# RMS norms summed by token columns, with the embedding projection placed around the norm ahead of gate/up and the context norm behind the value projection

### Which function is being tuned?

```python
def rmsnorm(x, g):
    return x * lax.rsqrt(mean(x * x, axis=-1, keepdims=True) + EPS) * g

# first block (u, y_conv, y_ret: input projection, convolution, retention)
y = concat(y_conv, y_ret) @ w_out
x = x + rmsnorm(y, mix_post_norm)                      # post1
h = rmsnorm(x, ffn_pre_norm)                           # fpre1
f = (silu(h @ w_gate) * (h @ w_up)) @ w_down
x = x + rmsnorm(f, ffn_post_norm)                      # fpost1
e = sigmoid(x @ w_ple_gate) * (p @ w_ple_proj)         # embedding gate, embedding projection
x = x + rmsnorm(e, ple_post_norm)                      # ple1
# second block, layer 0 on latent and context tokens, layer 1 on latent tokens
h = h + g_m * attention(modulate(rmsnorm(h), ...))     # m0 (context: c0), m1
h = h + g_f * swiglu(modulate(rmsnorm(h), ...))        # f0, f1
out = rmsnorm(h, norm_final)                           # final
```

### What does the change do?

Sums over features are now taken per token column: the squares are the stationary operand and one column of ones the moving one, so the sums of 128 tokens land in one column of 128 partitions. Root and reciprocal work on as many columns as there are blocks of 128 tokens, and TensorE spreads each column over all partitions by a transpose of its broadcast into PSUM, from where VectorE reads it while scaling. ScalarE squares the stage's output (from PSUM, or from the residual), VectorE adds the squares up, and the last pair's squares go to TensorE without being added. The embedding projection's weights are loaded ahead of gate/up: its first of four pairs of tiles runs between `post1` and `fpre1`, the other three behind `fpre1`; ScalarE takes its results. The context norm's sums run behind the value projection of the first block, and the low parts for the embedding gate are taken between the residual additions.

```diff
-PHASES = [("in_u", 4), ("in_f", 6), ("in_v", 2), ("out", 4), ("gu", 22), ("dn", 12), ("pp", 1), ("pg", 4)]
+PHASES = [("in_u", 4), ("in_f", 6), ("in_v", 2), ("out", 4), ("pp", 1), ("gu", 22), ("dn", 12), ("pg", 4)]
...
+SPREAD = ["pre1", "post1", "fpre1", "fpost1", "ple1", "m0", "f0", "m1", "f1", "final"]
 SUMMED = {"post1": "out", "fpost1": "dn", "ple1": "pg", "f0": "wo0", "m1": "dn0", "f1": "wo1", "final": "dn1"}
-NORMS = ["pre1", "post1", "fpre1", "fpost1", "c0", "ple1", "m0", "f0", "m1", "f1", "final"]
+NORMS = ["pre1", "c0", "post1", "fpre1", "fpost1", "ple1", "m0", "f0", "m1", "f1", "final"]
...
+        rstd_ps, sums_ps, acc_ps = ps[:, 4, :], ps[:, 7, 0:NT // P], ps[:, 7, SEQ:NT]
...
+                act.wait_ge(S("sum_ready"), NORMS.index(name) + 1)
+                nc.scalar.activation(rcol[:, t0 // P:n // P], sums(name)[:, t0 // P:n // P], ACT.Sqrt, scale=1.0 / D,
+                                     bias=eps[:, 0:1]).then_inc(S("root_ready"), 1)
+            def square_pair(ph, name, n, p, src=None):
+                m = list(SUMMED).index(name)
+                new = square_sums(name, n)[0]
+                if p:
+                    act.wait_ge(S("acc_ready"), 3 * m + p)
+                if src is None:
+                    pair_done(act, ph, 0, p)
+                    src = pair_banks(p % 2, n)
+                elif n == NT and p == 3:
+                    for o in range(2):
+                        if o == 0:
+                            act.wait_ge(S("tile_ready"), 1 + (name == "m1"))
+                        else:
+                            act.wait_ge(bank_free, ph.pair0 + p + 3)
+                        nc.scalar.activation(new[:, o, :], src[:, 2 * p + o, 0:n], ACT.Square).then_inc(S("sq_new"), 1)
+                    return
+                else:
+                    act.wait_ge(bank_free, ph.pair0 + p + 3)
+                    src = src[:, 2 * p:2 * p + 2, 0:n]
+                nc.scalar.activation(new, src, ACT.Square).then_inc(S("sq_new"), 2)
+            def stream_summed(ph, name, n, src=None):
+                for j in range(ph.steps):
+                    high_step(ph, 0, j)
+                    if name == "post1" and j == 0:
+                        act.wait_ge(S("p_in"), 16)
+                        nc.scalar.activation(pth[:], ptf[:], ACT.Copy).then_inc(S("p_hi"), 1)
+                    if j and j % ph.per_pair == 0:
+                        square_pair(ph, name, n, j // ph.per_pair - 1, src)
+                if name == "post1":
+                    high_step(PH["pp"], 0, 0)
                 preload(ACT.Sqrt)
-                act.wait_ge(S("sum_ready"), NORMS.index(name) + 1)
-                nc.scalar.activation(rstd[:, t0:n], ps[:, 4, t0:n], ACT.Sqrt, scale=1.0 / D, bias=eps[:, 0:1])\
-                    .then_inc(S("root_ready"), 1)
+                square_pair(ph, name, n, 3, src)
+                root(name, n)
...
+            def take_pp(pair):
+                if pair < 3:
+                    act.wait_ge(S("pp_ready"), pair + 1)
+                else:
+                    act.wait_ge(units_done, PP0 + 2 + SLOTS)
+                nc.scalar.activation(ppo[:, 2 * pair:2 * pair + 2, :],
+                                     ps[:, PP_BANKS[pair], :].rearrange("p (a b) -> p a b", a=2), ACT.Copy).then_inc(S("pp_taken"), 1)
+            stream_summed(PH["out"], "post1", SEQ)
+            take_pp(0)
             norm("fpre1", h, SEQ, 0)
-            split("xr_ready", KT, y, SEQ, par_ap("ffn_pre"))
+            split("xr_ready", KT, y, SEQ, par_ap("ffn_pre"), {2: take_pp, 4: take_pp})
+            take_pp(3)
...
-            stream_only(PH["dn"])
-            act.wait_ge(bank_free, PH["pp"].pair0 + 2)
-            act.dma_start(ptf[:], pin).then_inc(S("p_in"), 16)
-            root("fpost1", SEQ)
-            act.wait_ge(S("ctx_in"), 16)
-            norm("c0", h, NT, t0=SEQ)
-            act.wait_ge(S("p_in"), 16)
-            nc.scalar.activation(pth[:], ptf[:], ACT.Copy).then_inc(S("p_hi"), 1)
-            high_step(PH["pp"], 0, 0)
+            stream_summed(PH["dn"], "fpost1", SEQ)
...
+            for p in range(4):
+                high_step(ph, 0, p)
+                if p:
+                    square_pair(ph, "ple1", SEQ, p - 1, ppo)
+                pair_done(act, ph, 0, p)
+                nc.scalar.activation(pair_banks(p % 2, SEQ), pair_banks(p % 2, SEQ), ACT.Sigmoid).then_inc(S("sigm_ready"), 1)
+            square_pair(ph, "ple1", SEQ, 3, ppo)
+            preload(ACT.Sqrt)
...
+                tokens_ = range(t0 // P, n // P)
+                def column(part, first, last):
+                    for t in tokens_:
+                        mm = nc.tensor.matmul(sums(name)[:, t:t + 1], part[:, t * P:t * P + P], ones[:, 0:1],
+                                              start=first and t == tokens_[0], stop=last, skip_group_check=True)
+                    return mm
                 if name in SUMMED:
-                    pe.wait_ge(S("acc_ready"), 9 * list(SUMMED).index(name) + 9)
-                    mm = nc.tensor.matmul(ps[:, 4, 0:n], ones[:], square_sums(name, n)[1], start=True, stop=True)
+                    s_ = list(SUMMED).index(name)
+                    new, acc = square_sums(name, n)
+                    pe.wait_ge(S("acc_ready"), 3 * s_ + 3)
+                    column(acc, True, False)
+                    for o in range(2):
+                        pe.wait_ge(S("sq_new"), 8 * s_ + 7 + o)
+                        mm = column(new[:, o, :], False, o == 1)
                 else:
                     tiles = sum(KT for other in NORMS[:m] if other not in SUMMED)
                     for k in range(KT):
                         pe.wait_ge(S("sq_ready"), tiles + k + 1)
-                        mm = nc.tensor.matmul(ps[:, 4, t0:n], ones[:], sq[:, k, t0:n], start=k == 0, stop=k == KT - 1)
+                        mm = column(sq[:, k, :], k == 0, k == KT - 1)
                 mm.then_inc(S("sum_ready"), 1)
+                if name in SPREAD:
+                    pe.wait_ge(S("rcol_ready"), m + 1)
+                    for t in range(4 if name == "m0" else n // P):
+                        mm = nc.tensor.transpose(rstd_ps[:, t * P:t * P + P], rcol[:, t:t + 1].to_broadcast([P, P]), ident[:])
+                    mm.then_inc(S("rstd_ready"), 1)
...
+            norm_sum("c0", NT, SEQ)
...
+            def project_p(pair):
+                b = PP_BANKS[pair]
+                for o in range(2 * pair, 2 * pair + 2):
+                    c = slice(o % 2 * SEQ, o % 2 * SEQ + SEQ)
+                    for k in range(2):
+                        mm = three(ps[:, b, c], flat[k][0][:, o * P:o * P + P], flat[k][1][:, o * P:o * P + P],
+                                   pth[:, k, :], ptl[:, k, :], k == 0 and o % 2 == 0, k == 1)
+                if pair < 3:
+                    mm.then_inc(S("pp_ready"), 1)
+                else:
+                    mm.then_inc(units_done, 2)
             norm_sum("post1", SEQ)
+            slots = [unit_ready(PH["pp"], 0, 0, half) for half in range(2)]
+            flat = [(wh[:, s, :, :].rearrange("p a b -> p (a b)"), wl[:, s, :, :].rearrange("p a b -> p (a b)")) for s in slots]
+            pe.wait_ge(S("p_lo"), 1)
+            project_p(0)
             norm_sum("fpre1", SEQ)
+            project_p(1)
+            pe.wait_ge(S("pp_taken"), 1)
+            project_p(2)
+            project_p(3)
+            pe.wait_ge(S("pp_taken"), 3)
...
-            norm_sum("c0", NT, SEQ)
-            ph = PH["pp"]
-            pe.wait_ge(S("p_lo"), 1)
-            slots = [unit_ready(ph, 0, 0, half) for half in range(2)]
-            flat = [(wh[:, s, :, :].rearrange("p a b -> p (a b)"), wl[:, s, :, :].rearrange("p a b -> p (a b)")) for s in slots]
-            for pair in range(4):
-                pe.wait_ge(bank_free, ph.pair0 + pair + 1)
-                for o in range(2 * pair, 2 * pair + 2):
-                    for k in range(2):
-                        mm = three(tile_bank(pair % 2, o % 2, SEQ), flat[k][0][:, o * P:o * P + P],
-                                   flat[k][1][:, o * P:o * P + P], pth[:, k, :], ptl[:, k, :], k == 0 and o % 2 == 0, k == 1)
-                if pair < 3:
-                    mm.then_inc(S("pp_ready"), 1)
-            mm.then_inc(units_done, 2)
...
-                link(V.reciprocal(rstd[:, t0:n], rstd[:, t0:n]))
+                V.reciprocal(rcol[:, t0 // P:n // P], rcol[:, t0 // P:n // P]).then_inc(S("rcol_ready"), 1)
+                if name in SPREAD:
+                    dve.wait_ge(S("rstd_ready"), SPREAD.index(name) + 1)
...
-                    V.tensor_tensor(y[:, k, 0:n], src[:, k, 0:n], rstd[:, 0:n], ALU.mult).then_inc(S("xr_ready"), 1)
+                    V.tensor_tensor(y[:, k, 0:n], src[:, k, 0:n], rstd_ps[:, 0:n], ALU.mult).then_inc(S("xr_ready"), 1)
...
+                def add_and_low(k):
+                    if k < KT:
+                        add(k)
+                    if k >= 2:
```

(152 more changed lines are left out.)

49 lines of the change are left out of this document (19 added, 30 removed).

### What does the profiler show before the change?

The page is one execution under the profiler, slowest core; times in us unless marked ns, Lnnn a source line. Parts: engine busy times, 40 slices in busy tenths (PEclk is TensorE's granted clock), DMA queues, the critical chain, the costliest instruction groups (busy, mean ns, idle before and its releaser), DMA issues.

```text
span 1540.8 us, 25514 instructions
## 1 busy us (share of the span) xinstructions
PE 1392.1 (90%) x8734; PEld 1234.1 (80%) x8734; DVE 819.4 (53%) x1380; ACT 590.9 (38%) x938; POOL 806.3 (52%) x370
## 2 busy tenths in 40 slices
PE   5977899997789999696999999999699898799996
PEld 5976799996667878474788888888499877799996
DVE  5887755688843544736555556353504263711144
ACT  6434544444333434523332323222321264444442
POOL 3775488894535453140434444544174122588894
PEclk8998899998899999897999999999799998899998
DMA  7643377784322222010655554534094101355562
GB/s 278 228 131 137 123 273 274 277 308 144 116 67 71 83 69 83 14 55 28 224 184 191 190 215 169 203 137 177 25 258 116 41 2 54 109 179 179 187 205 95
DMA packets 82163, 227.16 MB, mean 147 GB/s; under 512 B 23872, under 2 KB 29248, under 8 KB 81856
## 3 DMA queue, kind: packets, MB, share of 16 engines
q1 hardware_dynamic: 81664, 224.91, 43.3%
q10 hardware_dynamic: 448, 1.57, 0.5%
HBM read 222.26 MB, written 1.05 MB: 145 GB/s over the span
## 4 chain that ended last, share of the span: by engine, by line
PE 43%; issue 33%; POOL 15%; DVE 6%; ACT 1%; DMA 1%; SPq 1%; POOLq 0%; DVEq 0%; ACTq 0%
POOL wl L475 14%; PE ps L859 11%; PE ps L860 11%; PE ps L861 11%; PE ps L902 1%; PE ps L901 1%; PE ps L900 1%; PE ps L1123 1%; PE ps L1137 1%; PE ps L1049 1%; PE ps L1075 1%; DVE rstd L1182 1%; PE ps L1115 1%; SPq L375 1%; DVE sq L1300 1%
## 5 line engine op out<-in xcount | busy, mean ns | idle before, releaser
L475 POOL TENSOR_TENSOR wl<-raw,wh 128x1024 fp32r<-128x1024 f32 x310 | 751.5, 2444 | 642.6 <-ACT wh L548 642.1
L859 PE MATMUL ps<-xh,wh 128*128 128x256 f32 (+1 forms) x1728 | 569.6, 330 | 53.5 <-DVE xl L1219 27.2
L860 PE MATMUL ps<-xl,wh 128*128 128x256 f32 (+1 forms) x1728 | 562.2, 325 | 0.0
L861 PE MATMUL ps<-xh,wl 128*128 128x256 f32 (+1 forms) x1728 | 561.8, 325 | 0.0
L548 ACT ACTIVATE wh<-raw 128x1024 fp32r<-128x1024 f32 x310 | 319.4, 1054 | 329.1 <-PE ps L861 211.1
L859 PEld LDWEIGHTS ps<-xh,wh 128*128 128x128 f32 x1728 | 336.2, 195 | 97.4 <-issue 55.5
L861 PEld LDWEIGHTS ps<-xh,wl 128*128 128x128 f32 x1728 | 336.7, 195 | 24.8
L860 PEld LDWEIGHTS ps<-xl,wh 128*128 128x128 f32 x1728 | 336.9, 195 | 23.2
L861 PE MATMUL ps<-fh,wl 128*128 128x256 f32 (+1 forms) x528 | 169.7, 321 | 0.0
L860 PE MATMUL ps<-fl,wh 128*128 128x256 f32 (+1 forms) x528 | 169.0, 320 | 0.0
L859 PE MATMUL ps<-fh,wh 128*128 128x256 f32 (+1 forms) x528 | 167.7, 318 | 0.0
(11 more groups left out here) (188 smaller groups left out, 1639.9 us busy)
## 6 DMA issues: line engine op xcount, KB each, us to landing
raw<-wall SPq DMA_DIRECT2D x310, 512.0 KB, 3.9
ada_late<-wada SPq DMA_DIRECT2D x56, 512.0 KB, 3.3
ada<-wada SPq DMA_DIRECT2D x40, 512.0 KB, 3.5
bias<-rpb SPq DMA_DIRECT2D x16, 256.0 KB, 7.7
h<-xin SPq DMA_DIRECT2D x2, 1024.0 KB, 7.1
sww<-qk SPq DMA_DIRECT2D x32, 64.0 KB, 2.0
csb<-cond SPq DMA_DIRECT2D x1, 1024.0 KB, 8.1
sw<-u ACTq DMA_DIRECT2D x2, 512.0 KB, 6.7
```

The costliest lines, as they stand in the source:

```text
L475: nc.gpsimd.tensor_tensor(wl[:, slot, :, :], raw[:, slot, :, :], wh[:, slot, :, :].bitcast(F32), ALU.subtract).then_inc(lo_ready, 1)
L859: nc.tensor.matmul(o, wa, xa, start=start, stop=False, skip_group_check=True)
L860: nc.tensor.matmul(o, wa, xb, start=False, stop=False, skip_group_check=True)
L861: return nc.tensor.matmul(o, wb, xa, start=False, stop=stop, skip_group_check=True)
```

### What were the times without the change?

| What | Value |
|---|---|
| time, median of 3 runs | 1538.76 us (1537.3 to 1539.34) |
| profiled execution's own time | 1542.9 us |
| span of the profiled execution | 1540.8 us |
| TensorE matmul busy | 1392.1 us (90%), 8734 rows |
| VectorE busy | 819.4 us (53%) |
| ScalarE busy | 590.9 us (38%) |
| GpSimd busy | 806.3 us (52%) |
| mean granted TensorE clock | 0.947 |
| DMA | 227.16 MB, mean 147 GB/s |

### What happened to the run time?

Faster: a run takes 1.7% less time than it did.

The changed kernel took 1511.33 us (median of 4 runs, 1510.12 to 1514.93) against 1538.03 us before (median of 4 runs, 1534.23 to 1539.34): 26.7 us less. The ratio of the means is 0.9834 with a 95% interval of 0.9812 to 0.9855, so the gain is 1.7%: clear of the spread, and under 2%. The profiled execution took 1510.12 us with a span of 1508.3 us, 32.5 us under the span before. Of these 32.5 some 6 are spread between executions: the one profiled before took 1542.9 us, 4.9 over its median, and this one 1.2 under its own.

The account below looks back on a forecast made before the run. TensorE was taken to wait at stage borders for the norm's serial chain on VectorE and ScalarE. Gains of 6 + 12 + 5 + 1.5 + 13 - 3 = 34 us, less 3 for hand-overs, gave 1508 us, range 1499 to 1521.

Parts of the forecast that it names:

- Norms behind a stage of the second block: Final norm and norm ahead of the last gate/up: 3 us gained each; the two 512-token norms: 6 us each, 12 together.
- the new chain of the final norm: From the last matmul's end to the scaling: estimated at about 3.6 us, against 6.6 us before.
- Norm behind the embedding gate: VectorE's backlog behind the embedding gate goes too: a gain of 5 us.
- Norm behind the first output projection: Gain of only 0.5 us, since a weight conversion now stands ahead of its last square.
- Norm ahead of the first attention: The norm ahead of the first attention gains 1 us.
- Start of the kernel: The prediction's sum held no term for the kernel's first norm.
- Embedding and context work: Without projection and context norm there, low parts woven in, the embedding gate starts effectively at 372, not near 385: 13 us.
- the projection ahead of gate/up: The moved embedding projection costs about 3 us again there, where it only partly fits in idle time.
- the 3 us taken off for hand-overs: Deduction of 3 us from the summed gain of 34 us, for hand-overs.

### Why was the prediction right in its sum and wrong in some of its steps?

The main cause of the 26.7 us is that each norm's serial chain between two stages became shorter. With the norms summed by token columns alone, and the embedding projection, the context norm and the low parts of the embedding gate back in their old places, the kernel took 1508.8 us (ratio 0.9803, 0.9774 to 0.9832), no slower than the whole change at 1511.33 us (0.9834, 0.9812 to 0.9855). The forecast was 1508 us with a range of 1499 to 1521, and a chance of 0.95 for faster. Faster it is, by 1.7%; a gain of 2%, which 1508 us would have been, lies outside the interval.

- **Norms behind a stage of the second block: right, sizes a little high.** 3 us each were expected at the 256-token norms and 6 at the 512-token ones, 18 together; 16.2 were measured (2.4, 2.0, 5.6, 6.1). The term that was mis-sized is the new chain of the final norm, put at 3.6 us: it is 4.55, since each small step still costs a hand-over and 0.2 to 1.5 us. With sums, root and reciprocal over the whole tile again in these four norms, and squares left on ScalarE, the kernel took 1519.92 us and the four borders grew by 7.2 us; so less than half goes with the token columns, and by difference the other 9.0 us with taking squares and the last sum off VectorE. A reciprocal of 256 columns took 1.76 us and of 512 columns 3.37: 6.3 ns per column. A drain of 512 columns took 0.69 us and of 1024 columns 1.22: 1.0 ns per column. The Trainium skill ("VectorE: DVE Perf Modes", First, the fixed hardware budget) says that the reciprocal is an iterative divide with a repeat count of 8. The factor of 6 per column between these rows fits such a repeat; no run here shows that it comes from it.
- **Norm behind the embedding gate: right.** 5 us were expected as VectorE's backlog goes, 4.3 measured (9.21 to 4.90 us). Before, VectorE began to square the third of the four pairs of output tiles 1.6 us after the last matmul (409.24 against 407.65).
- **Norm behind the first output projection: wrong, small.** 0.5 us was expected, none came: 6.35 us before, 6.36 after.
- **Norm ahead of the first attention: wrong, small.** 1 us was expected, 0.2 were lost. The column sums there (32 rows of small matmuls, each tile with its own) took 6.96 us at a granted clock of 0.50 and finished 2.4 us after the last square, before 1.6; that and the transposes (1.12 us) took the gain of the reciprocal (1.75 to 0.17 us).
- **Start of the kernel: the step that failed.** The sum had no term for the first norm of the kernel. Its small matmuls wait until 13.03 us for the identity tile, which only the transposes behind them read (before, the sums began at 7.64), then last 6.96 us, and ScalarE rounds the first weights only behind the root that follows: the first block's output projection starts 5.2 us late. With the identity tile loaded right behind the first tokens the projection came 4.5 us earlier (120.92); with the weights rounded ahead of the root 1.6 us earlier. The kernels took 1509.36 and 1507.17 us; by time neither is clearly apart from the changed kernel.
- **Embedding and context work: the place was right, the reason wrong.** Some 13 us were expected between the first feed-forward network and the end of the gate because projection and context norm are gone from there, less 3 for the projection ahead of gate/up; the shorter norm behind the network had no term. The stretch from the network's end to the gate's end did shrink by 14.5 us. But with the norms alone it had shrunk by 7.0 already: 4.7 by the shorter norm (7.54 to 2.85 us), much of the rest by the context norm's quicker reciprocal (1.75 to 0.16 us). The moves themselves won 7.5 us behind the network and lost 6.3 ahead of its end: 3.5 at the norm behind the output projection, where one more weight conversion and a table load stand ahead of ScalarE's last square, 2.4 for the projection, 1.3 for the context norm's work in the first stage, with 0.8 back. With only the projection put back the kernel took 1507.87 us. The moves are worth nothing that these runs can measure. The prediction saw that weight conversion but only took it off the norm's gain, which it put at 0.5 us; against the norms alone it costs 3.5.

That the forecast lies 3 us from the measurement is partly luck. Its terms, which add up to 34.5 us (34 as written), have 33.8 against them in the traces: 4.4 and 11.7 at the second block's norms, 4.3 behind the embedding gate, -0.2 ahead of the first attention, 14.5 up to the gate's end, -0.9 ahead of the network's end. So the moves, with the norm behind the network among them, nearly made good what the other norms fell short. The 5.2 us lost at the start had no term, and the 3 us taken off for hand-overs, for which no row was given, stood in for more than half of them. What is left, 28.6 us, is near the 26.7 between the medians.

### What carries over to other kernels?

A sum over features that is wanted per token should land as one column per 128 tokens: root and reciprocal then cost 0.2 to 0.3 us each, for two columns as for four, and a transpose spreads the result. Squares that are added up first keep the small matmuls few: where each of eight tiles had its own, they took up to 6.96 us and the norm gained nothing (10.29 to 10.46 us). Count what every engine has in program order ahead of the link that you shorten: a conversion, a table load or a wait for a DMA ahead of it can give the time back, and a move that empties one border may fill another. A change that touches all places of a kind needs a term for each of them, the first and the least prominent too.

### What did the runs show of the hardware that was not expected?

The cost of the small matmuls, with 128x128 squares as weights and one column of ones moving, goes by the clock, and in two of the three borders below the clock had fallen. Four stretches of the changed kernel, by window (us, then busy us and rows of TensorE matmuls, weight loads, VectorE, ScalarE, GpSimd, granted clock, DMA):

```profile
core 0: us, PE busy (x) PEld busy (x) DVE busy (x) ACT busy (x) POOL busy (x), PEclk, DMA share, GB/s
13.00:20.00 7.00, 6.96 (x32) 6.90 (x32) 0.43 (x3) 1.32 (x2) 0.00 (x0) 1.00 0.96 387
161.80:166.10 4.30, 4.27 (x32) 4.20 (x32) 2.22 (x7) 2.27 (x7) 0.00 (x0) 0.85 0.00 2
404.20:411.20 7.00, 6.96 (x32) 6.90 (x32) 4.14 (x12) 2.83 (x7) 0.00 (x0) 0.50 0.00 0
364.60:365.70 1.10, 1.04 (x8) 0.97 (x8) 0.69 (x1) 0.01 (x1) 0.00 (x0) 1.00 0.94 343
```

At 364.60, right behind a busy stage, 8 rows take 1.04 us at a granted clock of 1.00 (2.4 GHz): 0.13 us a row. At 404.20, after 6.7 us in which TensorE ran only column sums and transposes, 32 rows take 6.96 us at 0.50 (1.2 GHz): 0.22 us a row. At 161.80 the same 32 rows, behind the first pair of the embedding projection, take 4.27 us at 0.85. With the identity tile loaded right behind the first tokens and nothing else changed, that pair stands ahead of them too, and they took 6.96 us:

```profile
157.03 6.96 PE L978 MATMUL ps<-ones,sq 128*128 128x1 f32 x32 [1.17 <-ACT sq L639]
```

Why the clock came back later there stays open. The Trainium skill ("TensorE: Matmul & The Clock Gate", What's actually happening) names these two levels; the granted clocks of 1.00 and 0.50 agree. In the first stretch, from 13.00, the granted clock reads 1.00 while each row takes 0.22 us, as at 0.50; what the clock was there stays open.

Reading the scale factor from PSUM cost VectorE nothing: the scaling at the final norm takes 3.22 us for 8 tiles, and took 3.25 us in the kernel before with the factor in SBUF.
